# A streaming encoder layer with a mixture of experts: the first expert tile's down product in plain fp32

### Which function is being tuned?

```python
def _hmoe(x, ...):
    ...
    for e in range(N_EXPERTS):
        hid = jax.nn.silu(t @ w_gate[e]) * (t @ w_up[e])     # (rows, 1024) @ (1024, 512), twice
        out = out + combine[:, e:e + 1] * (hid @ w_down[e])  # (rows, 512) @ (512, 1024)
```

### Which lines change?

The hidden rows of the first tile are copied to SBUF as they are, and the first tile's down product reads them and the landed chunks 4 and 5 as plain float32, one product where there were three passes. For this tile these chunks and rows are neither rounded nor split. The next load of each of the two buffers waits for the product that reads it. VectorE raises the five semaphores of the missing steps by one at the start, so that later tiles count as before.

```diff
+        hidT_plain = at("xh", FT, P, plus=J * D)
...
-            loads((4, 5), 1, 1)
+            for c in (4, 5):
+                sp.wait_ge(chunk_used[c], 1)
+                chunk(c, 1)
...
-            turned_hidden(0)
+            act.wait_ge(hT_full, 1)
+            act.copy(hidT_plain.rearrange("p f n -> p (f n)"), NM[:, 0, :]).then_inc(hT_hi, 1)
             act.wait_ge(t_out, 16 * J)
-            high_chunk(4, 0)
             act.wait_ge(extra_ready, 1)
             act.wait_ge(head_out, H * 64 + 64 + 16 * H)
-            high_chunk(5, 0)
...
+            def first_down():
+
+                pe.wait_ge(hT_hi, 1)
+                for c in (4, 5):
+                    pe.wait_ge(chunk_in[c], 16)
+                    for half in range(2):
+                        for m in range(FT // 2):
+                            f = (c % 2) * (FT // 2) + m
+                            last = pe.matmul(PJ[:, 2 + half, :], hidT_plain[:, f, :], moe_raw[c][:, m, half * 512:(half + 1) * 512],
+                                             start=f == 0, stop=f == FT - 1)
+                    last.then_inc(chunk_used[c], 1)
...
-            down(1)
+            first_down()
...
+            for ready in (chunk_hi[4], chunk_hi[5], chunk_lo[4], chunk_lo[5], hidT_ready):
+                dve.sem_inc(ready, 1)
...
-            rest_of_hidden(0)
-            low_chunk(4, 0)
-            low_chunk(5, 0)
```

### Where does the old version spend its time?

The page is one execution under the profiler, slowest core; times in us unless marked ns, Lnnn a source line. Parts: engine busy times, 40 slices in busy tenths (PEclk is TensorE's granted clock), DMA queues, the critical chain, the costliest instruction groups (busy, mean ns, idle before and its releaser), DMA issues.

```text
span 985.7 us, 16691 instructions
## 1 busy us (share of the span) xinstructions
PE 948.5 (96%) x5934; PEld 836.5 (85%) x5934; DVE 667.4 (68%) x871; ACT 548.1 (56%) x621; POOL 273.9 (28%) x188
## 2 busy tenths in 40 slices
PE   7999999999999998999999999989899999999986
PEld 6998899889889987899999977778688888888874
DVE  6497788679769866211111123589999898998966
ACT  6647364544826554333333224558777877788753
POOL 3214334222413321434443342014111010110161
PEclk9999999999999999999999999999999999999999
DMA  9553152232314220333333288389999999999987
GB/s 269 230 165 107 25 149 64 69 107 61 93 37 133 64 86 22 96 86 85 85 87 90 92 273 327 141 282 328 412 415 413 413 414 414 415 413 414 383 213 188
DMA packets 146792, 201.07 MB, mean 204 GB/s; under 512 B 13640, under 2 KB 89822, under 8 KB 146628
## 3 DMA queue, kind: packets, MB, share of 16 engines
q1 hardware_dynamic: 138538, 173.17, 50.5%
q0 software_dynamic: 4656, 16.21, 5.5%
q10 hardware_dynamic: 3562, 11.23, 2.9%
HBM read 176.62 MB, written 23.97 MB: 203 GB/s over the span
## 4 chain that ended last, share of the span: by engine, by line
PE 75%; DVE 9%; DMA 4%; issue 4%; ACT 3%; POOL 2%; SPq 2%; DVEq 0%; POOLq 0%; ACTq 0%
PE PJ L507 63%; DVE MEM_R L2217 3%; PE NM L1505 2%; POOL MEM L893 2%; PE MS L1478 2%; PE PJ L1435 1%; DMA t_rows<-MEM 1%; PE MS L1712 1%; SPq L674 1%; DMA MEM<-expert_rows,MEM 1%; PE PJ L1357 1%; DMA RAW_VG<-in_w_in_dram 1%; DVE MEM L2048 1%; PE MS L1498 1%; DVE MEM L1944 1%
## 5 line engine op out<-in xcount | busy, mean ns | idle before, releaser
L507 PE MATMUL PJ<-MEM_R 128*128 128x272 f32 (+2 forms) x4848 | 775.8, 320 | 10.8 <-DVE MEM_R L2133 3.9
L507 PEld LDWEIGHTS PJ<-MEM_R 128*128 128x128 f32 x4848 | 694.1, 188 | 73.3 <-issue 8.5
L767 POOL TENSOR_TENSOR MEM_R<-RAW,MEM_R 128x1024 fp32r<-128x1024 f32 x75 | 186.5, 2494 | 338.6 <-ACT MEM_R L917 338.6
L2217 DVE TENSOR_TENSOR MEM_R<-CHUNK,MEM_R 128x2048 fp32r<-128x2048 f32 x100 | 224.9, 2288 | 15.6 <-ACT MEM_R L1206 14.5
L1206 ACT CAST MEM_R<-CHUNK 128x2048 fp32r<-128x2048 f32 x100 | 189.4, 1911 | 17.1 <-DMA CHUNK<-in_w_gate_dram 6.8
L917 ACT CAST MEM_R<-RAW 128x1024 fp32r<-128x1024 f32 x78 | 81.4, 1049 | 124.6 <-DMA RAW<-in_w_pb_dram 40.6
L2117 DVE TENSOR_TENSOR MERGED<-PJ,MEM 128x544 f32<-128x544 f32 x14 | 10.1, 724 | 131.9 <-PE PJ L507 131.9
L849 POOL COPY MEM<-MEM 128x1 uint32 (+1 forms) x16 | 19.7, 1233 | 228.2 <-PE MS L1712 228.2
L1944 DVE SCALAR_TENSOR_TENSOR MEM<-MEM 128x548 f32<-128x548 f32 x72 | 56.8, 790 | 9.1 <-DVE MEM L1944 1.9
L1224 ACT CAST MEM_R<-MS 128x1024 fp32r<-128x1024 f32 x17 | 17.3, 1016 | 24.1 <-PE MS L1712 24.1
L997 ACT COPY MEM<-PJ 128x272 f32<-128x272 f32 x24 | 9.0, 377 | 32.8 <-PE PJ L507 32.8
(11 more groups left out here) (353 smaller groups left out, 923.4 us busy)
## 6 DMA issues: line engine op xcount, KB each, us to landing
CHUNK<-in_w_gate_dram SPq DMA_DIRECT2D x34, 1024.0 KB, 9.8
CHUNK<-in_w_up_dram SPq DMA_DIRECT2D x34, 1024.0 KB, 10.9
CHUNK<-in_w_down_dram SPq DMA_DIRECT2D x34, 1024.0 KB, 10.0
RAW<-in_w_in_dram SPq DMA_DIRECT2D x54, 512.0 KB, 3.7
expert_rows<-MEM ACTq DMA_DIRECT2D x15, 512.0 KB, 6.0
expert_rows<-MEM SPq DMA_DIRECT2D x10, 512.0 KB
kept_rows<-MEM SPq DMA_DIRECT2D x4, 1024.0 KB
RAW<-in_w_pa_dram SPq DMA_DIRECT2D x8, 512.0 KB, 3.7
```

The source lines that it names most:

```text
L507: ins = pe.matmul(out, w(a), x(b), start=first and n == 0, stop=last and n == 2)
L767: tt(lo, raw[slot], hi.bitcast(F32), ALU.subtract).then_inc(lo_done, 1)
L2217: tt(moe_hl[c][1], moe_raw[c], moe_hl[c][0].bitcast(F32), ALU.subtract).then_inc(chunk_lo[c], 1)
```

### How fast was the old version?

| what | before |
|---|---|
| time, median of 3 runs | 986.64 us (986.58 to 994.72) |
| time of the profiled execution | 987.5 us |
| span of the profiled execution | 985.7 us |
| granted TensorE clock, mean share of full speed | 0.996 |
| TensorE matmul busy | 948.5 us, 96% |
| VectorE busy | 667.4 us, 68% |
| ScalarE busy | 548.1 us, 56% |
| three-pass products (L507) | 775.8 us, 4,848 instructions |
| rounding of chunks (L1206) | 189.4 us, 100 instructions |
| low parts of chunks (L2217) | 224.9 us, 100 instructions |

### What was expected?

TensorE paces the loop, so delay by the third tile's hidden rows (705.50) carries to the end: 3.4 us late, less 1 us, gives 2.4 us more, 989.0 us; 8 in 10 between 985.3 and 992.8, within 1% at 0.94.

### Faster or slower?

Change in run time: +0.31%.

The changed kernel takes 992.03 us (median of 22 executions, 988.97 to 996.18) where the kernel before takes 987.0 us (22 executions, 985.72 to 994.72). The ratio is 1.0031, with a 95% interval of 1.0015 to 1.0046: slower by 1.5 to 4.5 us. It is not the ratio of the two medians, 1.0051: the times before lie in two groups, 13 from 985.72 to 987.86 us and 9 from 990.64 to 994.72 us, and the median falls into the lower one; the means, 989.04 and 992.36 us, give 1.0034. One execution of the kernel before (1193.87 us) and one of the kernel with a longer product alone (3077.86 us) lie far outside all others and are left out of the ratios.

What follows compares the result with a forecast made beforehand.

Steps and rivals of the forecast that it cites:

- The main cause: Between second and third tile, the next down chunks' loads wait for TensorE's product, not the splits; gate and up loads behind wait too.
- The times of the loads: Next two down chunks: issued at 676.97 and by 679.5 before, at 682.1 and 685.7 us with the change.
- The product: First tile's down product on TensorE: 24 passes, 5.82 us, become 8 plain products, 7.2 us, costing TensorE 1.4 us.
- the delay after the load: Second new down chunk rounded 8.9 us after issue, at 694.6 not 688.35; 14.3 us of work follows, ending 3.4 us late.
- a less crowded load: The later down loads meet less crowding, which may give back 1 us of the 3.4 us delay.
- The strongest rival: Late chunks land in 5 us, VectorE's saved 5 us shorten TensorE's 3.36 us wait; kernel takes 985 us; no separate chance given.
- What VectorE was spared: VectorE loses two splits (4.96 us) and one of 0.7 us; little arrives, as it next waits for slot weights and gate.

### Why was the prediction right, and where it was short?

**The main cause** is the one that was forecast: the next two down chunks are loaded late. Their buffers were free for reloading once VectorE had split them; now they are free only when TensorE has multiplied with them. With that wait alone put into the kernel before, the stage between the second and the fourth tile's gate product took 43.70 us for 41.53 us, and the kernel 1.0029 of its time; with the change but the loads early again it took 41.07 us, and the kernel 0.9994 of the time before. The whole change: 43.34 us and 1.0031, within 1% as forecast.

**The times of the loads** were forecast as 682.1 and 685.7 us, from the start of the product and its length. Measured, after taking off the 3.95 us by which that trace already runs late at the start of the stage, the first is issued at 682.20 and the issue of the second ends at 686.0.

**The product** was forecast at 7.2 us for 8 plain products, from the 0.45 us of the prompt state's with half the columns. It took 7.03 us for 5.82 us: 1.2 us more, where 1.4 was said. Each is 7.03 / 8 = 0.88 us, and the trace shows it as two instructions. The Trainium skill ("FP8 and Floating Point Precision", section "TensorE Precision Notes") says that plain fp32 takes four passes through the array. With passes of 0.227 us (48 in 10.91 us in the loop) that gives an estimate of 0.91 us, and this case's trace agrees to 3%. The forecast added this cost nowhere but in the time at which the second chunk's buffer comes free, and rightly: six added passes in the kernel before left the stage at 41.52 us.

**The term that was too large** is the delay after the load. The second chunk's rounding was put at 694.6 us, 8.9 us behind its issue as before, and the hidden rows 3.4 us late, less 1 us for a less crowded load: 2.4 us. Measured, on the same clock, the rounding began at 693.06 us, 7.1 us behind the issue, and the hidden rows were 1.8 us late. The work from that rounding to the turning of the hidden rows (a rounding, four splits, small steps and two short steps on the products) was put at 14.3 us and took 14.24 us. The second chunk was not waited for at all: ScalarE waited 7.02 us for the first chunk, and then had a result and turned rows to do before it took the second. The chain ran through the first chunk's load, not the second's. The strongest rival, that late chunks land in 5 us and VectorE's saved work makes the kernel faster, did not come about: the first chunk took 7.00 us.

**What VectorE was spared** was said to arrive little, and it did. VectorE lost two splits and a smaller one, some 5.5 us of work, but then stood idle 4.39 us for the slot weights, which TensorE makes: its next step began 12.66 us after the start of the stage for 13.92 us before. With late loads and all splits kept, the stage is 0.36 us longer than with the whole change (43.70 for 43.34 us).

**What was left out** is the scatter of the clock. The forecast time of 989.0 us is 2.4 us above the one time known then; the ratio of 1.0031 is 3.1 us (0.0031 x 987.0; interval 1.5 to 4.5), of which the stage shows 1.8. What is over, as far as the runs tell, goes with the granted clock (last section), which was no term of the sum, and the measured 992.03 us lies near the upper end of 985.3 to 992.8. So the cause and the direction were foreseen, but that 2.4 comes so near 3.1 us is in part luck: a term somewhat too large stands where the clock's share is missing.

### What carries over to other kernels?

Before a step that copies or converts a landed buffer is taken out, ask what else it did: here the rounding and the split also freed the landing buffers 5 to 7 us sooner than the product does, and that head start was worth more than the 5.5 us of VectorE's work. If the step must go, a plain copy by an engine that has time keeps the early load (41.07 us for 43.34 us of the stage). A load queue in one order makes a late buffer a hole for all loads behind it: look for a stretch in which the GB/s fall, 367 to 88 here.

### What did the runs show of the hardware?

TensorE's granted clock falls to half, 1.2 for 2.4 GHz, for some microseconds here and there, and mostly not at the same places in every execution. In the profiled execution after, the windows show it in one stretch told of below and in these three, none of which lies in work that the change touches (columns as above, the third number from the end is the clock):

```profile
395.00:397.50 2.50, 2.29 (x10) 2.30 (x11) 0.87 (x3) 0.00 (x0) 2.38 (x1) 0.50 0.01 4
635.00:637.50 2.50, 2.50 (x7) 1.98 (x6) 2.19 (x14) 2.50 (x2) 0.53 (x1) 0.50 0.57 223
950.00:952.50 2.50, 2.50 (x7) 1.98 (x6) 1.72 (x1) 0.00 (x0) 2.05 (x1) 0.50 0.85 333
```

TensorE had waited shortly before each of them, 2.34, 0.96 and 2.65 us. The kernel before had 1.00 in these three, after waits as long (2.35, 0.96 and 2.72 us). In the timeline after, the same work is longer by what the clock takes:

```profile
634.50 8.28 PE L1534 MATMUL PJ<-MEM 128*128 128x256 f32 x24
...
948.19 16.81 PE L508 MATMUL PJ<-MEM_R 128*128 128x512 f32 x60 [2.65 <-issue]
```

The 24 instructions of the first row took 5.43 us before, the 60 of the second 13.95 us. At 389.94 us the kernel after is still 0.95 us early; behind the first stretch, at 401.81, it is 1.80 us late, and behind the second, at 669.04, 3.95 us. So of the 8.3 us between the two spans, 3.95 had come up before the place of the change, 1.81 in the stage, 0.32 in the loop and about 2.9 in the second of these rows; all else together took 0.6 us less.

One such fall stands at the same place in all five traces, right behind TensorE's wait ahead of the third tile's hidden rows. Windows there of the kernel before, of the changed kernel and of the kernel with late loads alone:

```profile
705.00:707.50 2.50, 1.99 (x6) 1.50 (x7) 2.50 (x3) 1.59 (x3) 0.00 (x0) 0.60 1.03 404
...
712.50:715.00 2.50, 2.50 (x6) 2.04 (x7) 2.50 (x2) 2.50 (x2) 0.00 (x0) 0.50 1.03 403
...
705.00:707.50 2.50, 0.71 (x4) 0.71 (x4) 2.50 (x3) 1.55 (x2) 0.00 (x0) 0.50 1.03 412
```

The turning and the 48 instructions behind that wait took 1.12 and 12.27 us before, 0.66 and 12.59 us with the change, 1.12 and 12.93 us with late loads alone; in the next tile of the kernel before the same take 0.60 and 11.16 us. So the whole change loses no more to the clock at this place than the kernel before; late loads alone lose 0.7 us more.

The times follow this clock: executions of the kernel before with a mean clock of 0.997 took 985.98 to 986.66 us, those with 0.985 took 991.92 to 993.68 us. At one clock the changed kernel is still the slower: at 0.985 it took 993.79 and 995.77 us, and at 0.993 990.15 us (median of four), the kernel before 988.78 and 989.08 us. A line through all executions with a known clock (28 before, 22 with the change, 11 or 12 of each experiment), with one slope for all kernels, gives 0.54 us for each 0.001. On that line, against the kernel before at the same clock, the change costs 1.6 us (95% interval 1.1 to 2.2), near the 1.8 us of the stage; late loads alone cost 0.9 us (0.3 to 1.5), less than their stage's 2.17 us, which the runs do not explain; the change with the loads early again (by a plain copy) -0.4 us (-1.0 to 0.2), six added passes alone -0.6 us (-1.2 to 0.1). The executions with the change were measured apart from the others.

The other half of the change's 3.1 us goes with the clock itself: the two kernels with late loads had the lower mean clock, 0.989 each, where the other three had 0.992 to 0.995. Whether the late loads bring that about, or chance does, stays open. In the trace with the change, the falls that the kernel before lacks lie elsewhere, and with the loads early the last of them came too (the 60 instructions took 16.81 us there).

The Trainium skill ("TensorE: Matmul & The Clock Gate", section "Part 1: The HAM clock gate") knows only these two levels of the clock. The traces agree, with 0.50 in the lowest windows and 1.00 in most. Of the rise within a run of matmuls it says that its point varies from one execution to the next. No run here was made to show that.
